# One decoder layer on four cores: the samples' B products move to VectorE, and the last chunk is taken group by group

### What does this kernel compute?

```python
xn = rms_norm(hp, norm_pre_mix[l])
q, k, v, gb, gc, hc = split_proj(xn @ w_in[l])
a = swa_prompt(q, k, v, attn_sinks[l], bias_band, mask_band)
u = gc * hc
c = gb * causal_conv(u_ext, conv_w[l], L)
mix = jnp.concatenate([a, c], axis=-1) @ w_out[l]
hp = hp + rms_norm(mix, norm_post_mix[l])
hp = hp + rms_norm(swiglu(rms_norm(hp, norm_pre_ffn[l]), w_gate[l], w_up[l], w_down[l]), norm_post_ffn[l])
...
# the same for the samples hs, with swa_sample and their conv state
```

### What was edited?

VectorE sums group C's products of the first six of the eight B chunks (24 new operations of 128x1024), into a part of `xt` that held the operands of the previous tokens. It does so in portions between its other work from behind the probabilities on. TensorE multiplies these six chunks for A and B alone and folds the sums into group C's bank behind chunk 36. The first OUT sums move behind the conv taps. In DOWN the fold moves from the last chunk to the last but two, and the last chunk is done for A, B, C in turn with the sums of squares between; the norm's statistics get banks of their own, and ScalarE and VectorE take the last steps in an order in which one group's root and gain overlap another's.

```diff
--- before.py
+++ after.py
 SUMMED_K = {S_OUT: range(1, 12, 2), S_DOWN: range(1, 40, 2)}
+SUMMED_K[S_B] = range(6)
 for s in range(S_FF, S_DOWN):
...
 SUMMED_K[S_FF] = range(SKEW, 15, 2)
-SUMMED = [FIRST[s] + k for s in range(S_OUT, SETS) for k in SUMMED_K[s]]
+SUMMED = [FIRST[s] + k for s in sorted(SUMMED_K) for k in SUMMED_K[s]]
 H_TILE = [sum(FF_WIDTHS[:i]) * QUADS // P for i in range(len(FF_WIDTHS) + 1)]
...
         part_b0, late = place("part_b0", [P, SLOT], late)
-        part = ((part_a0, part_a1), (part_b0, part_b1))
+        part = {s: ((part_a0, part_a1), (part_b0, part_b1))[(s - S_OUT) % 2] for s in range(S_OUT, SETS)}
 
...
         chunk_used, early_done = sem("chunk_used"), sem("early_done")
-        summed, folded = sem("summed"), sem("folded")
+        summed, folded, b_folded = sem("summed"), sem("folded"), sem("b_folded")
 
...
                 engine.wait_ge(folded, s - S_OUT + 1)
+            elif g == C and s == S_B:
+                engine.wait_ge(b_folded, 1)
             elif g == C or s == S_KV:
...
 
+        def part_of(s, t, at, n):
+
+            if s == S_B:
+                return xt[:, KT // NS * t + at // PREV:KT // NS * t + (at + n) // PREV, len(OWNS) * GN:]
+            return part[s][t][:, at:at + n]
+
         def slot_of(c):
...
 
-            return NS * sum(1 for i in SUMMED if i <= c)
+            return NS * sum(PER[SET_OF[i]] for i in SUMMED if i <= c)
 
...
         HP_BANK, H_BANK = (7, 1, 2), (0, 7, 0)
-        X_SUM, MIX_SUM, HP_SUM, Y_SUM = 3, 6, 0, 7
+        X_SUM, MIX_SUM, HP_SUM, Y_SUM = 3, 6, 0, (7, 0, 1)
 
...
         E_QT, E_KVT, E_S, E_SD, E_P, E_PV, E_PD, E_PVD, E_UT, E_BT = 9, 13, 15, 18, 21, 25, 27, 29, 31, 37
+        E_BF = 36
         E_HP, LAG = FIRST[S_FF] + SKEW, 2
...
                 load_table(ACT.Sqrt)
-                for g in OWNS:
-                    square_of_sums(S_DOWN, N_Y, g)
-                    root_of(N_Y, Y_SUM, g)
+                square_of_sums(S_DOWN, N_Y, A)
+                square_of_sums(S_DOWN, N_Y, B)
+                root_of(N_Y, Y_SUM[A], A)
+                square_of_sums(S_DOWN, N_Y, C)
+                root_of(N_Y, Y_SUM[B], B)
+                root_of(N_Y, Y_SUM[C], C)
 
...
                         pe.wait_ge(filled, 3)
-                        pe.wait_ge(zb_ready, 3)
+                        pe.wait_ge(zb_ready, 2)
                 elif s == S_FF:
...
                 pe.wait_ge(filled, 5)
-                pe.wait_ge(summed, summed_by(FIRST[s + 1]))
+                pe.wait_ge(summed, summed_by(FIRST[s + 1] - 1))
                 for t in range(NS):
...
                         mm = nc.tensor.matmul(acc(s, C)[GN * j:GN * j + GN], fold[:, GN * t:GN * t + GN],
-                                              part[(s - S_OUT) % 2][t][:, j * n:j * n + n],
-                                              start=False, stop=closes and t == NS - 1)
-                mm.then_inc(folded, 1)
+                                              part_of(s, t, j * n, n),
+                                              start=False, stop=closes and t == NS - 1, skip_group_check=s == S_B)
+                mm.then_inc(b_folded if s == S_B else folded, 1)
 
...
                             continue
-                        if g == C and k == last and s_ in (S_OUT, S_DOWN):
+                        if g == C and k == (last if s_ == S_OUT else last - 2) and s_ in (S_OUT, S_DOWN):
                             folded_in(s_, False)
-                        opens = k == 0 and region(s_, g)[1] == 0
+                        first = len(SUMMED_K[S_B]) * PER[S_B] if s_ == S_B and g == C else 0
+                        opens = k == first and region(s_, g)[1] == 0
                         if s_ == S_KV:
...
                             mm = nc.tensor.matmul(acc(s_, g)[GN * j:GN * j + GN], operand(s_, g, k), slot_of(c)[:, at:at + n],
-                                                  start=opens, stop=k == last and not (g == C and S_FF <= s_ < S_DOWN),
+                                                  start=opens, stop=k == last and not (g == C and (S_FF <= s_ < S_DOWN or s_ == S_B)),
                                                           skip_group_check=shared)
...
                         continue
+                    if c == CHUNKS - 1:
+                        break
                     products(c, OWNS + (PREVS if s_ == S_KV else ()))
...
                         folded_in(s_ - 1, True)
+                    if c == E_BF:
+                        folded_in(S_B, True)
                     if c == E_PREV:
...
                                 mm.then_inc(h_t, 1)
-                for g in OWNS:
-                    sum_squares(N_Y, Y_SUM, g)
+                products(CHUNKS - 1, (A,))
+                products(CHUNKS - 1, (B,))
+                sum_squares(N_Y, Y_SUM[A], A)
+                products(CHUNKS - 1, (C,))
+                sum_squares(N_Y, Y_SUM[B], B)
+                sum_squares(N_Y, Y_SUM[C], C)
 
...
 
-                of = mix if s_ == S_OUT else xf if s_ < S_DOWN else h_op
+                of = xt if s_ < S_OUT else mix if s_ == S_OUT else xf if s_ < S_DOWN else h_op
                 n = WIDTH[s_] * QUADS
...
                     dve.wait_ge(landed[lead_of(c) % RING], landed_by(c))
-                    for t in range(NS):
-                        into, x = part[(s_ - S_OUT) % 2][t][:, 0:n], of[:, k, OWN + t:OWN + t + 1]
-                        if k == SUMMED_K[s_][0]:
-                            nc.vector.tensor_scalar(into, slot_of(c), x, None, ALU.mult).then_inc(summed, 1)
-                        else:
-                            dve.wait_ge(summed, summed_by(c) - NS + t - 1)
-                            nc.vector.scalar_tensor_tensor(out=into, in0=slot_of(c), scalar=x, in1=into,
-                                                           op0=ALU.mult, op1=ALU.add).then_inc(summed, 1)
+                    before = summed_by(c) - NS * PER[s_]
+                    for i in range(PER[s_]):
+                        for t in range(NS):
+                            into, x = part_of(s_, t, 0, n), of[:, k * PER[s_] + i, OWN + t:OWN + t + 1]
+                            rows = slot_of(c)[:, i * n:i * n + n]
+                            if s_ == S_B:
+                                rows = rows.rearrange("p (a b) -> p a b", b=PREV)
+                            if k == SUMMED_K[s_][0] and i == 0:
+                                nc.vector.tensor_scalar(into, rows, x, None, ALU.mult).then_inc(summed, 1)
+                            else:
+                                dve.wait_ge(summed, before + NS * i + t - 1)
+                                nc.vector.scalar_tensor_tensor(out=into, in0=rows, scalar=x, in1=into,
+                                                               op0=ALU.mult, op1=ALU.add).then_inc(summed, 1)
 
...
                           esk_d[:].rearrange("p s g -> p (s g)"), DKEYS)
+                sums(S_B, (0,))
                 for i in range(NT // 4):
...
                                           ps[0:OWN, PO_BANK + i]).then_inc(own_probs_out, 1)
+                sums(S_B, (1, 2))
                 for i in range(2):
...
                                           ps[:, PV_BANK + i, 0:GROUP * OWN].rearrange("p (j n) -> p j n", n=OWN)).then_inc(pv_out, 1)
+                sums(S_B, (3,))
                 for g in OWNS:
...
                 nc.vector.tensor_copy(pd_own[:], ps[0:1, PDO_BANK, 0:NS * HEADS]).then_inc(pd_out, 1)
+                sums(S_B, (4,))
                 dve.wait_ge(pvd_done, 1)
...
 
-                dve.wait_ge(pvd_out, 1)
-                sums(S_OUT, (1,))
+                sums(S_B, (5,))
 
...
                     own.link(nc.vector.tensor_tensor(conv_acc[:], conv_acc[:], conv_tap[:], ALU.add))
-                sums(S_OUT, (3, 5))
+                dve.wait_ge(pvd_out, 1)
+                sums(S_OUT, (1, 3))
                 dve.wait_ge(b_t, 1)
...
                 dve.wait_ge(conv_done, 3)
-                sums(S_OUT, (7, 9, 11))
+                sums(S_OUT, (5, 7, 9, 11))
                 dve.wait_ge(gain_in, 16)
...
                     sums(S_DOWN, [k for k in SUMMED_K[S_DOWN] if H_TILE[i] <= k < H_TILE[i + 1]])
-                for g in OWNS:
-                    gained(S_DOWN, N_Y, G_POST_FFN, g)
+                def finished(g):
+
                     inverse(N_Y, g)
-                    dve.wait_ge(zg_ready, 3 + g + 1)
                     nc.vector.scalar_tensor_tensor(out=y_sb[:, g], in0=zg[:, g], scalar=scale_of(N_Y, g), in1=hp[:, g],
                                                    op0=ALU.mult, op1=ALU.add).then_inc(y_ready, 1)
+
+                gained(S_DOWN, N_Y, G_POST_FFN, A)
+                gained(S_DOWN, N_Y, G_POST_FFN, B)
+                dve.wait_ge(zg_ready, 3 + B + 1)
+                finished(A)
+                gained(S_DOWN, N_Y, G_POST_FFN, C)
+                finished(B)
+                dve.wait_ge(zg_ready, 3 + C + 1)
+                finished(C)
```

### Where does the old version spend its time?

The page is one execution under the profiler, slowest core; times in us unless marked ns, Lnnn a source line. Parts: engine busy times, 40 slices in busy tenths (PEclk is TensorE's granted clock), DMA queues, the critical chain, the costliest instruction groups (busy, mean ns, idle before and its releaser), DMA issues.

```text
span 506.4 us, 11438 instructions; the slowest of 8 cores (446.5 to 506.4 us)
## 1 busy us (share of the span) xinstructions
PE 484.9 (96%) x5331; PEld 185.2 (37%) x5331; DVE 326.1 (64%) x227; ACT 48.8 (10%) x122; POOL 15.4 (3%) x29
## 2 busy tenths in 40 slices
PE   4969999999999999999999999999999999999995
PEld 3533346665643333323233232334444323222221
DVE  1040003511589047939969949969779799999943
ACT  3012012400020023010001010001000010000002
POOL 3000121000100000000000000000000000000000
PEclk9989999999999999999999999999999999999998
DMA  7999999999999997999999999999999999999951
GB/s 278 413 431 428 343 353 428 426 400 349 340 368 408 427 383 294 428 430 427 425 426 428 427 428 425 421 425 424 426 422 430 427 428 427 426 424 430 428 241 64
DMA packets 16319, 199.48 MB, mean 394 GB/s; under 512 B 2043, under 2 KB 2253, under 8 KB 3328
## 3 DMA queue, kind: packets, MB, share of 16 engines
q1 hardware_dynamic: 15120, 195.57, 93.5%
q0 software_dynamic: 1008, 2.96, 1.6%
q10 hardware_dynamic: 144, 0.22, 0.1%
HBM read 197.50 MB, written 1.50 MB: 393 GB/s over the span
## 4 chain that ended last, share of the span: by engine, by line
PE 75%; DMA 11%; DVE 8%; issue 6%; SPq 1%; ACT 0%
PE ps L632 62%; DMA ring<-in_weights 11%; DVE part_b L878 7%; PE ps L627 5%; PE ps L592 3%; PE ps L546 2%; SPq L352 1%; PE ps L772 0%; PE ps L756 0%; PE ps L761 0%; PE ps L734 0%; PE ps L603 0%; DVE y_sb L1015 0%; DVE zg L863 0%; DVE part_b L875 0%
## 5 line engine op out<-in xcount | busy, mean ns | idle before, releaser
L632 PE MATMUL ps<-ring,xf 128*32 128x512 f32 (+1 forms) x1976 | 197.3, 557 | 0.0
L632 PEld LDWEIGHTS ps<-ring,xf 128*32 128x32 f32 x1976 | 63.4, 110 | 127.4 <-issue 127.4
L632 PE MATMUL ps<-ring,h_op 128*32 128x512 f32 x896 | 98.8, 593 | 3.2 <-DMA ring<-in_weights 3.2
L632 PE MATMUL ps<-ring,xt 128*32 128x256 f32 x1536 | 88.9, 388 | 5.0 <-DMA ring<-in_weights 4.9
L878 DVE SCALAR_TENSOR_TENSOR part_b<-ring,h_op,part_b 128x2048 f32<-128x2048 f32 x38 | 86.2, 2347 | 0.0
L878 DVE SCALAR_TENSOR_TENSOR part_a<-ring,xf,part_a 128x2048 f32<-128x2048 f32 (+1 forms) x36 | 75.3, 2170 | 0.0
L878 DVE SCALAR_TENSOR_TENSOR part_b<-ring,xf,part_b 128x2048 f32<-128x2048 f32 (+1 forms) x34 | 70.9, 2161 | 0.0
L632 PEld LDWEIGHTS ps<-ring,xt 128*32 128x32 f32 x1536 | 49.6, 112 | 40.7 <-DMA ring<-in_weights 6.4
L632 PEld LDWEIGHTS ps<-ring,h_op 128*32 128x32 f32 x896 | 27.9, 110 | 71.6 <-issue 60.1
L632 PE MATMUL ps<-ring,mix 128*32 128x512 f32 x336 | 37.0, 593 | 0.0
L627 PE MATMUL ps<-ring,xt 128*32 128x512 f32 x224 | 27.9, 595 | 0.0
(11 more groups left out here) (143 smaller groups left out, 178.4 us busy)
## 6 DMA issues: line engine op xcount, KB each, us to landing
ring<-in_weights SPq DMA_DIRECT2D x76, 2048.0 KB, 15.8
ring<-in_narrow SPq DMA_DIRECT2D x16, 1536.0 KB, 12.1
ring<-in_weights SPq DMA_DIRECT2D x8, 1024.0 KB, 15.7
x_p<-in_x_prev SPq DMA_DIRECT2D x1, 1024.0 KB, 19.5
x_q<-in_x_in SPq DMA_DIRECT2D x1, 768.0 KB, 5.0
bias<-bias_rows POOLq DMA_DIRECT2D x2, 384.0 KB, 12.5
gain<-in_gains POOLq DMA_DIRECT2D x1, 768.0 KB, 21.5
out_y_q<-y_sb SPq DMA_DIRECT2D x3, 256.0 KB, 2.0
```

Source lines behind the costliest of these rows:

```text
L632: mm = nc.tensor.matmul(acc(s_, g)[GN * j:GN * j + GN], operand(s_, g, k), slot_of(c)[:, at:at + n], start=opens, stop=k == last and not ( ...
```

### How long did it take before?

| What | Value |
|---|---|
| Time, median of 3 | 508.19 us (507.92 to 508.78) |
| Time of the profiled execution, and its span | 508.19 us, 506.4 us |
| Spans of the working cores | 504.9, 504.7, 506.4, 504.8 us |
| Granted clock of the working cores | 0.992 to 0.994 |
| TensorE (PE) busy | 484.9 us, 96% |
| VectorE (DVE) busy | 326.1 us, 64% |
| ScalarE (ACT) busy | 48.8 us, 10% |
| Transfer rate over the span | 393 GB/s |
| Transfer rate from about 203 to 474 us, by slices of 12.7 us | 421 to 430 GB/s |
| Chain that ended last | PE 75%, DMA 11%, DVE 8%, issue 6% |

### Did it help?

Change in run time: -1.1%.

The kernel after takes 502.55 us (median of 4, 501.84 to 503.60) against 508.41 us (median of 4 executions beside it, 507.92 to 508.78): ratio 0.9887, 95% interval 0.9867 to 0.9908: faster by 1.1%, and clear of 1. The profiled execution of after took 503.25 us, that of before 508.19 us, 4.9 us apart; the spans of the slowest cores, 501.5 and 506.4 us, are as far apart.

A forecast was written before the change was run, and what follows sets the result against it. TensorE was taken to bound the stretch from 110 to 200 us, the transfers 203 to 487 us. 508.2 - 4.4 - 0.5 = 503.3 us, a little lost to ring slots gives 503.6 us, range 502.2 to 506.2 us.

The forecast's parts named there:

- The main cause: B stage: TensorE bounds the stretch, busy without a break from 110 to 200 us; net 4.4 us less work.
- The size of it: B stage: six chunks at 0.88 us give 5.3 us less on TensorE, one half-width fold adds 0.9 us.
- That it reaches the end: Gate: transfers run flat out from 203 to 487 us, restart with TensorE's A, B, C order, and inherit its lead.
- VectorE's operations: B sums: 24 new operations of 128x1024, about 1.2 us each, 28 us in all.
- VectorE's room: Up to OUT's normalisation: VectorE free near 169 us, normalisation due near 171 us; off the path, narrowly.
- 512 us: Other side: at 1.6 us a sum, VectorE falls 10 us behind, group A's normalisation stalls TensorE some 8 us; slower 0.05.
- The B product: VectorE's work behind the B sums: it stays near 150 us.
- A little lost to ring slots: Ring: slots that VectorE now frees later cost a little, taking the sum from 503.3 to 503.6 us.
- The end: Last norm: group A's statistics no longer wait for C's products; 0.5 us less.

The follow-up runs named there:

- the new end alone: The kernel after without the B sums on VectorE and their fold, TensorE multiplying all eight B chunks for A, B and C; 507.85 us, ratio 0.9993 to the kernel before.
- the B sums and the old end: The kernel after with DOWN's fold ahead of C's last-chunk products, sums of squares behind, norm group by group; 504.04 us, ratio 0.9915 to the kernel before.

### Why was the prediction right?

In short: the prediction said that TensorE bounds the B stage, that it loses 4.4 us of work there, that VectorE has room for what it takes on, and that the end of the kernel is worth 0.5 us: 503.6 us, between 502.2 and 506.2 us. The kernel took 502.55 us.

- **The main cause.** The gain is TensorE's work that left the B stage. With VectorE making all 24 sums but TensorE keeping group C's products, the time was 507.73 us, ratio 0.9989 (0.9979 to 0.9999), the same as with the new end alone (507.85 us): nothing of that gain was left. With the B sums and the old end it was 504.04 us, ratio 0.9915 (0.9902 to 0.9928).
- **The size of it.** Forecast: 5.3 us of products less 0.9 us of fold, 4.4 us. Between the turning of the probabilities and the last sum of squares at the gate TensorE took 99.59 us before and 95.28 us after, 4.31 us less, and on the other working cores the same to 0.01 us. With three chunks summed in place of six it was 1.72 us less; the two together make 0.86 us for a chunk (0.88 us forecast) and 0.87 us for the fold (0.9 us forecast).
- **That it reaches the end.** Forecast: the transfers, which run flat out from 203 us on, leave the gate earlier by as much as TensorE does. From the last sum of squares at the gate to the landing that ends the chain it is 487.10 - 198.80 = 288.30 us before and 482.66 - 194.53 = 288.13 us after. On the slowest core of each of the six other kernels that were run it lies between 288.3 and 288.6 us. Everything from there on is one block that is shifted by what happens ahead of it.
- **VectorE's operations.** Forecast: 1.2 us for one of 128x1024. Measured: 4.85 us for four, 1.21 us each, that of 2048 columns 2.27 us (18.19 us for eight). The Trainium skill, "VectorE: DVE Perf Modes", in the section on the TRN2 errata, gives (N+151)/0.96 ns for a float32 `tensor_tensor` add of N columns, which makes an estimate of 1.22 us for 1024. The trace comes out near it for this operation with a scalar, at a pace of 1.21 us; a single record lasts 1.27 us, as neighbours overlap a little.
- **VectorE's room: right in kind, wrong in size.** The prediction called it narrow: free at 169 us, 2 us ahead of OUT's first norm, so that 10 us more would cost TensorE some 8 us and make 512 us. It was free at 164.55 us, 7.04 us ahead of the norm. With 10 us more on VectorE the kernel took 503.54 us, and TensorE's stretch was 95.27 us, unchanged. Two terms were off. The B product was left at 150 us, but it waits for TensorE's transposes, which had moved forward with TensorE, so it ended at 146.3 us. And VectorE's idle time before that product (2.72 us) was not counted as room. With 20 us more the kernel took 512.05 us, ratio 1.0085 (1.0059 to 1.0110): the room lies between them. The idle times of the kernel after give 2.72 + 7.04 = 9.8 us up to the norm; with 10.04 us more the norm began 0.16 us late, and nothing behind it did. TensorE itself needs only the norm's result, for which there is a little more room: VectorE idles another 0.78 us within group A's norm and is through it at 174.7 us, and TensorE's transposes of it begin at 176.47 us. Some 12 us in all is an estimate that no run tested.
- **A little lost to ring slots: not seen.** The prediction added 0.3 us for slots that VectorE frees later. From gate to landing the four working cores took 288.30 to 288.56 us before and 288.08 to 288.31 us after, so there is no such loss; the cores differ by as much as the 0.3 us. With VectorE 10 us late the transfers idled from 140 to 160 us (378 and 359 GB/s) in place of at the gate.
- **The end.** Forecast 0.5 us. From the landing to the last operation it took 16.74 us before and 16.22 us after. With the new end alone the kernel took 507.85 us, ratio 0.9993 (0.9983 to 1.0002): by the medians this is not told from nothing, by the traces it is there (16.73 or 16.74 us on all four working cores before, 16.22 us on all four after). From the end of group C's products to the last operation it is 1.0 us shorter (4.52 to 3.53 us), but these products start 0.45 us later behind the landing, 0.31 us of it for group A's sum of squares, which is now ahead of them.
- **The last microsecond: chance.** The medians differ by 5.9 us, the traces by 4.9 us, and the two parts alone multiply to 0.9915 x 0.9993 = 0.9908, 503.7 us, at the edge of the whole change's interval. The recorded spans of the cores say where the difference comes from. In an execution some working cores can be late by up to 1.8 us, ahead of all that the change touches, since a stretch at half clock met Q products with no wait behind it to hide it (4.48 us for 48 records in place of 2.80 us). Of 35 executions of the kernel before beside the experiments, 31 had a late core by their spans (the slowest 505.4 us or more) and took 507.27 us or more, and four had none (505.0 us or less) and took 506.34 to 506.89 us; the four of the measured ratio took 507.92 us or more, so they are of the first kind. Of the four of after two had one (slowest spans 501.5 and 501.8 us, times 503.25 and 503.60 us) and two had none (500.0 us, times 501.85 and 501.84 us). Like with like the change is worth 508.4 - 503.4 = 5.0 us with a late core and, by the mean of those four, 506.7 - 501.85 = 4.9 us without, where 4.9 us was forecast. The median of 502.55 us lies between the two kinds, and that it is a microsecond under the forecast is chance, not a further gain.

### What carries over to other kernels?

Find the last place where the engine that you relieve still sets the pace of the transfers; here what was saved ahead of it arrived at the end in full, though the transfers bound the rest, and a stretch whose length stays the same in the variants (288 us) shows it. An engine's room is the sum of its idle times up to its first deadline, counted in the schedule after the change: what it waits for moves forward too. Price a fold or another fixed cost once and the pieces that pay for it each, since here one fold used up the gain of one chunk. Before explaining a microsecond that the sum lacks, compare executions whose cores came equally late to the place that was changed.

### What did the runs show of the hardware?

- A wait can cost TensorE more than its length. With VectorE 20 us late, 5.17 us of idleness were followed by about 6 us at a granted clock of 0.50, the lower of its two levels, 1.2 of 2.4 GHz; 128 records took 16.85 us in place of 13.9 us. The stretch to the gate grew by 8.28 us, 3 us of it at the lower clock, though by the estimate from VectorE's norm (through at 184.0 us, TensorE there at 181.6 us at full clock) some 2.4 us of these 3 would have become a wait. The Trainium skill, "TensorE: Matmul & The Clock Gate", Part 1, names these two levels and says that the clock follows how busy the engine has been; the trace agrees, with 0.50 behind the wait and 1.00 ahead of it.
- What a stretch at half clock costs depends on what follows it. In the profiled execution of before 48 records took 4.48 us in place of 2.80 us on one core as on another: where the next chunk landed late, the wait for it was 0.27 us in place of 2.10 us and nothing was lost; where it had landed, the core stayed behind, with a span of 506.4 us against 504.9 us.
- VectorE reading the ring at full load does not slow TensorE's matmuls: in the kernel that makes the 24 sums and doesn't use them, with VectorE busy for 10.00 us from 100 to 110 us and 8.95 us from 110 to 120 us, the stretch from the turning of the probabilities to the gate was 99.59 us, as without the 24 operations.
